# A decoder layer whose first tile projects x before its root is known

**Profile.** The page is one execution under the profiler, slowest core; times in us unless marked ns, Lnnn a source line. Parts: engine busy times, 40 slices in busy tenths (PEclk is TensorE's granted clock), DMA queues, the critical chain, the costliest instruction groups (busy, mean ns, idle before and its releaser), DMA issues.

```text
span 2513.7 us, 40465 instructions
## 1 busy us (share of the span) xinstructions
PE 2490.9 (99%) x16196; PEld 2429.8 (97%) x16196; DVE 1548.6 (62%) x2494; ACT 1257.6 (50%) x1964; POOL 180.3 (7%) x523
## 2 busy tenths in 40 slices
PE   9999999999999999999999999999999999999999
PEld 8889999989999999999999999999999999999999
DVE  7668765556665454666545466654546664647865
ACT  5455554555444455444445544444555444556554
POOL 4201000100000010000001000000100000010000
PEclk9999999999999999999999999999999999999999
DMA  8555556554444656444465644446564444676665
GB/s 252 176 192 159 183 147 224 187 200 147 152 128 124 221 178 210 151 151 124 128 215 180 215 151 152 123 127 211 178 217 151 145 126 127 204 257 202 192 184 171
DMA packets 128250, 437.40 MB, mean 174 GB/s; under 512 B 13760, under 2 KB 23360, under 8 KB 127552
## 3 DMA queue, kind: packets, MB, share of 16 engines
q1 hardware_dynamic: 128064, 434.82, 53.9%
HBM read 403.48 MB, written 31.28 MB: 173 GB/s over the span
## 4 chain that ended last, share of the span: by engine, by line
PE 95%; DVE 2%; DMA 1%; ACT 1%; issue 1%; POOL 0%; SPq 0%; DVEq 0%; POOLq 0%; ACTq 0%
PE G L1721 29%; PE G L1722 28%; PE G L1723 28%; PE X L1773 2%; PE G L2014 1%; PE G L2015 1%; PE G L2016 1%; PE X L1831 1%; DMA stage<-in_w_up_units_dram 1%; PE X L1717 1%; DMA kept_lo<-w_lo 1%; DVE w_lo L1186 0%; PE X L1837 0%; PE X L1752 0%; PE X L1816 0%
## 5 line engine op out<-in xcount | busy, mean ns | idle before, releaser
L1721 PE MATMUL G<-h_hi,w_hi 128*128 128x384 f32 (+2 forms) x3072 | 998.6, 325 | 7.2 <-DVE w_lo L1186 4.0
L1722 PE MATMUL G<-h_hi,w_lo 128*128 128x384 f32 (+2 forms) x3072 | 988.4, 322 | 0.0
L1723 PE MATMUL G<-h_lo,w_hi 128*128 128x384 f32 (+2 forms) x3072 | 988.4, 322 | 0.0
L765 ACT ACTIVATE w_hi<-stage 128x1024 fp32r<-128x1024 f32 (+1 forms) x457 | 473.3, 1036 | 422.9 <-DMA stage<-in_w_up_units_dram 249.3
L1186 DVE TENSOR_TENSOR w_lo<-stage,w_hi 128x1024 fp32r<-128x1024 f32 (+1 forms) x457 | 546.4, 1196 | 133.6 <-ACT w_hi L765 133.2
L1721 PEld LDWEIGHTS G<-h_hi,w_hi 128*128 128x128 f32 x3072 | 580.2, 189 | 15.3 <-DVE w_lo L1186 5.2
L1722 PEld LDWEIGHTS G<-h_hi,w_lo 128*128 128x128 f32 x3072 | 580.1, 189 | 1.5
L1723 PEld LDWEIGHTS G<-h_lo,w_hi 128*128 128x128 f32 x3072 | 580.0, 189 | 0.0
L1721 PE MATMUL G<-y_hi,w_hi 128*128 128x384 f32 (+2 forms) x1056 | 341.3, 323 | 0.0
L1723 PE MATMUL G<-y_lo,w_hi 128*128 128x384 f32 (+2 forms) x1056 | 339.4, 321 | 0.0
L1722 PE MATMUL G<-y_hi,w_lo 128*128 128x384 f32 (+2 forms) x1056 | 339.3, 321 | 0.0
(11 more groups left out here) (236 smaller groups left out, 2712.8 us busy)
## 6 DMA issues: line engine op xcount, KB each, us to landing
stage<-in_w_up_units_dram SPq DMA_DIRECT2D x264, 512.0 KB, 3.6
w_lo<-kept_lo SPq DMA_DIRECT2D x145, 512.0 KB, 4.8
stage<-in_w_down_units_dram SPq DMA_DIRECT2D x96, 448.0 KB, 3.3
w_whole<-in_w_in_units_dram SPq DMA_DIRECT2D x72, 512.0 KB, 3.8
stage<-in_w_down_units_dram SPq DMA_DIRECT2D x48, 512.0 KB, 3.5
w_hi<-kept_hi SPq DMA_DIRECT2D x40, 512.0 KB, 3.7
w_whole<-in_w_gate_units_dram SPq DMA_DIRECT2D x33, 512.0 KB, 3.9
kept_lo<-w_lo SPq DMA_DIRECT2D x32, 512.0 KB, 5.2
```

The source lines that it names most:

```text
L765: act.activation(w_hi[s][:, 0:parts, :], whole[:, 0:parts, :], ACT.Copy).then_inc(hi_made, 1)
L1721: pe.matmul(ps[:, 0:w], l_hi, r_hi[:, 0:w], start=start, stop=False)
L1722: pe.matmul(ps[:, 0:w], l_lo, r_hi[:, 0:w], start=False, stop=False)
L1723: return pe.matmul(ps[:, 0:w], l_hi, r_lo[:, 0:w], start=False, stop=stop)
```

**Old kernel.**

- median of three runs: 2515.27 us
- profiled execution: its own time / its span: 2515.53 / 2513.7 us
- TensorE matmul busy: 2490.9 us (99%)
- TensorE weight load busy: 2429.8 us (97%)
- VectorE busy: 1548.6 us (62%)
- ScalarE busy: 1257.6 us (50%)
- GpSimd busy: 180.3 us (7%)
- chain that ended last, share of TensorE: 95%

**Reference program.**

```python
h = rmsnorm(x, g_pre_mix)                       # x * rsqrt(mean(x*x) + EPS) * gain
z, q, k, v, glow, og = jnp.split(h @ w_in, SPLIT_IDX, axis=-1)
gk = jax.nn.log_sigmoid((glow @ w_gk2 + b_gk2)) / 16
pool_out = pool_mixer(z, ...)                   # windows of 2, 4, 8, 16 tokens
gla_out = gla_mixer(q, k, v, gk, og, ...)       # gated linear attention, RMSNorm of each head
x = x + rmsnorm(concat(pool_out, gla_out) @ w_o, g_post_mix)
x = x + rmsnorm(conv_ffn(rmsnorm(x, g_pre_ffn)), g_post_ffn)
x = x + (p @ w_ple) * sigmoid(x @ w_ple_gate)
```

**Patch.** In the first tile units 0 to 3 (two of k, two of q) take the halves of `x * gain` instead of those of `h`; when their banks are emptied, now by VectorE, the root is multiplied in. The low-rank gate takes x itself with weights scaled by the gains, and runs among the blocks of units 0 and 1. `h` and its halves are made later, two blocks at a time beside units 1 to 4, for the value units and those after them. The first transfers are ordered anew, and the samples' states load later. In tile two (t = 1) the heads' roots are spread over their rows by a full-precision matmul of `rms_heads`, as in the first tile, without splitting them into halves on VectorE first.

```diff
@@ transfers
-            load_first_x()
+            load_first_x(0)
+            load_first_x(1)
+            sp.dma_start(const[:, 0:C_GK], packed[:, 0:C_GK]).then_inc(const_loaded, 16)
+            load_first_x(2)
             load_unit(0)
-            sp.dma_start(const[:, 0:C_GK], packed[:, 0:C_GK]).then_inc(const_loaded, 16)
+            load_first_x(3)
             load_unit(1)
...
+                if (kind, m) == ("in", 9) and t == 0:
+                    for b in range(2):
+                        sg = state_gla[0].rearrange("b (d h) k v -> h k b d v", h=2)[b]
+                        sp.dma_start(S_s[head_rows(b), :, :, :], sg).then_inc(s_loaded, 16)
@@ ScalarE
+            def raw_split(m):
+                act.wait_ge(first_x_loaded[m // 2], 16)
+                act.wait_ge(const_loaded, 16)
+                act.activation(raw_hi[:, m, :], xr[0][:, m, 0:width(0)], ACT.Copy,
+                               scale=gains[:, 0, m:m + 1]).then_inc(raw_hi_made, 1)
...
-            for m in range(KD):
+            for m in range(4):
                 square_x(0, m)
+            raw_split(0)
+            raw_split(1)
+            for m in range(4, KD):
+                square_x(0, m)
+            make_hi(0)
+            raw_split(2)
+            raw_split(3)
             act.wait_ge(built, 4)
             root_x(0)
-            make_hi(0)
-            for m in range(KD):
-                h_split(0, m)
-                if m == 1:
-                    make_hi(1)
-            make_hi(2)
-            copy_glow(0)
+            raw_split(4)
+            raw_split(5)
+            make_hi(1)
+            raw_split(6)
+            raw_split(7)
...
+                    if t == 0 and 1 <= m <= 4:
+                        h_split(0, 2 * m - 2)
+                        h_split(0, 2 * m - 1)
@@ VectorE
+            def raw_rest(m):
+                dve.wait_ge(raw_hi_made, m + 1)
+                dve.scalar_tensor_tensor(raw_lo[:, m, :], xr[0][:, m, 0:width(0)], gains[:, 0, m:m + 1],
+                                         exact(raw_hi[:, m, :]), ALU.mult, ALU.subtract).then_inc(raw_lo_made, 1)
...
+            def evacuate_raw(m):
+                w = width(0)
+                b, _n = out_bank((0, "in", m))
+                dve.wait_ge(*x_rooted.at(0))
+                dve.wait_ge(*tick((0, "in", m)))
+                if m < 2:
+                    last = dve.tensor_tensor(kT[:, m, 0:w], G[b][:, 0:w], rms_x[:, 0:w], ALU.mult)
+                else:
+                    last = dve.scalar_tensor_tensor(qT[:, m - 2, 0:w], G[b][:, 0:w], KDIM ** -0.5, rms_x[:, 0:w],
+                                                    ALU.mult, ALU.mult)
+                last.then_inc(emptied[b], 1)
+
+            def two_h(m):
+                norm_x(0, m)
+                norm_x(0, m + 1)
+                h_rest(0, m)
+                h_rest(0, m + 1)
...
+            for m in range(1, 4):
                 add_x(0, m)
-            dve.wait_ge(const_loaded, 16)
-            norm_x(0, 0)
-            for m in range(1, KD + 1):
-                if m < KD:
-                    norm_x(0, m)
-                if m in (1, 3):
-                    make_lo(m // 2)
-                h_rest(0, m - 1)
+            raw_rest(0)
+            raw_rest(1)
+            for m in range(4, KD):
+                add_x(0, m)
+            make_lo(0)
+            for m in range(2, 6):
+                raw_rest(m)
+            make_lo(1)
+            raw_rest(6)
+            raw_rest(7)
+            scale_glow_weights()
...
+                    if t == 0 and m == 0:
+                        norm_glow()
                     if t == 0 and m == 1:
+                        evacuate_raw(0)
+                        least_gate(0)
                         make_lo(n + 2)
+                        two_h(0)
+                        dve.wait_ge(built, 9)
+                        sum_gate(0)
+                        evacuate_raw(1)
+                    if t == 0 and 2 <= m <= 4:
+                        if m > 2:
+                            evacuate_raw(m - 1)
+                        two_h(2 * m - 2)
...
-                    if u:
+                    if u > 1:
                         split_rms_rows(u)
@@ TensorE
-                pe.wait_ge(*(rms_rows_made if t else heads_rooted).at(t))
+                pe.wait_ge(*(rms_rows_made if t > 1 else heads_rooted).at(t))
...
-                    if t:
+                    if t > 1:
                         last = pe.matmul(X[x][:, 0:width(t)], pair_rows[r, :], rms_rows[r, 0:width(t)], start=True, stop=True)
                     else:
                         last = pe.matmul(X[x][:, 0:width(t)], first_rows[r, :], rms_heads[r, 0:width(t)], start=True, stop=True)
...
+            def first_x_block(k):
+                if k == KD - 1:
+                    make_glow(0)
...
+                        if t == 0:
+                            pe.wait_ge(*h_lo_made.at(0, k))
...
-            units_by_block(0, 2, h_hi, h_lo, h_lo_made.at, 2, warm=20)
-            pe.wait_ge(tables_loaded, 16)
-            make_glow(0)
+            units_by_block(0, 2, raw_hi, raw_lo, raw_ready, 4, first_x_block, warm=4)
             make_gk(0)
...
+                    elif t == 0 and 2 <= m < 4:
+                        whole_unit(n, raw_hi, raw_lo)
```

More of the change, by code:

```diff
@@ L233, in hybrid_layer @@
         g_past = own("g_past", [P, 2, NF])
+        w_glow_raw = own("w_glow_raw", [P, KD, 32])
         g_state = own("g_state", [P, NSEQ, 2, NF])
@@ L294, in hybrid_layer @@
         h_first = at("h_first", [P, KD, 256 + NS], A_at)
+        raw_hi = at("raw_hi", [P, KD, 256 + NS], out_at, F32R)
+        raw_lo = at("raw_lo", [P, KD, 256 + NS], out_at + 4 * KD * (256 + NS), F32R)
+        assert out_at + 2 * 4 * KD * (256 + NS) <= A_at
         first = Space(xg_at, 2 * KD * TM)
@@ L369, in hybrid_layer @@
         x_squared, x_added = signal("x_squared", KD), signal("x_added", KD - 1)
+        raw_hi_made, raw_lo_made = sem("raw_hi_made"), sem("raw_lo_made")
+        glow_weights_scaled = sem("glow_weights_scaled")
         x_high_made, x_low_made = signal("x_high_made", [0] + [1] * LAST), signal("x_low_made", [0] + [1] * LAST)
@@ L372, in hybrid_layer @@
         h_hi_made, h_lo_made = signal("h_hi_made", KD), signal("h_lo_made", KD)
-        glow_made, glow_copied, gk_made = signal("glow_made"), signal("glow_copied"), signal("gk_made")
+        glow_made, glow_copied, gk_made = signal("glow_made"), signal("glow_copied", [0] + [1] * LAST), signal("gk_made")
+        first_glow_copied = sem("first_glow_copied")
         gk_abs_read, gk_logged, gk_min_made = signal("gk_abs_read"), signal("gk_logged"), signal("gk_min_made")
@@ L389, in hybrid_layer @@
         heads_spread = signal("heads_spread")
-        rms_high_made, rms_rows_made = signal("rms_high_made", [0] + [1] * LAST), signal("rms_rows_made", [0] + [1] * LAST)
+        rms_high_made, rms_rows_made = signal("rms_high_made", [0, 0] + [1] * (LAST - 1)), signal("rms_rows_made", [0, 0] + [1] * (LAST - 1))
         head_scaled, heads_gated = signal("head_scaled", HEADS), signal("heads_gated")
@@ L552, in store_y, with load_first_x @@
                 y_stored.did(sp.dma_start(of_tile(y_feat, t, KD)[:, first:last, :], y_out[:, first:last, 0:width(t)]), t, a)
[L554 to L557, removed]
-            load_first_x()
+            def load_first_x(a):
+                two = slice(2 * a, 2 * a + 2)
+                sp.dma_start(xr[0][:, two, 0:width(0)], of_tile(x_feat, 0, KD)[:, two, :]).then_inc(first_x_loaded[a], 16)
+            load_first_x(0)
+            load_first_x(1)
+            sp.dma_start(const[:, 0:C_GK], packed[:, 0:C_GK]).then_inc(const_loaded, 16)
+            load_first_x(2)
             load_unit(0)
-            sp.dma_start(const[:, 0:C_GK], packed[:, 0:C_GK]).then_inc(const_loaded, 16)
+            load_first_x(3)
             load_unit(1)
@@ L564, in _ @@
             load_unit(2)
+            for n in range(3, SLOTS):
+                load_unit(n)
             sp.dma_start(z_in[:, :], z_feat[:, :]).then_inc(states_loaded, 16)
             sp.dma_start(g_state[:, :, :, :], g_feat[:, :, :, :]).then_inc(states_loaded, 16)
[L567 to L571, removed]
             for n in range(SLOTS, len(UNITS)):
                 t, kind, m = UNITS[n]
+                if (kind, m) == ("in", 9) and t == 0:
+                    for b in range(2):
+                        sg = state_gla[0].rearrange("b (d h) k v -> h k b d v", h=2)[b]
+                        sp.dma_start(S_s[head_rows(b), :, :, :], sg).then_inc(s_loaded, 16)
                 if (kind, m) == ("down", 20) and t < LAST:
@@ L676, in _ @@
                 np_, zw = prompt(t), 16 + prompt(t) + (24 * NSEQ if small(t) else 0)
-                if t:
-                    pool.wait_ge(*tick((t - 1, "down", 3 * KD - 1)))
+                pool.wait_ge(*tick((t - 1, "down", 3 * KD - 1) if t else (0, "in", 3)))
                 for n in range(4):
@@ L791, in square_x @@
```

(72 more changed lines are left out.)

**Effect.** New time over old: 1.0018, so close to no change.

| | before | after |
|---|---|---|
| median | 2515.33 us (2511.83 to 2519.84, 20 runs) | 2519.43 us (2515.57 to 2526.32, 20 runs) |
| profiled execution: its own time / its span | 2515.53 / 2513.7 us | 2515.68 / 2514.0 us |

The ratio is 1.0018, with a 95% interval of 1.0011 to 1.0024: 4.1 us slower. The profiled execution after is the second fastest of its 20 and differs from that of before by 0.15 us only, so the median has to be explained from more than this one profile.

A forecast was written before the change was run, and what follows sets the result against it. The prediction took TensorE, 99% busy, to bound the kernel; value units 3 us late, less about 0.8 us won in tile two, were netted as 2.4 us slower, less a little absorbed later: 2517.3 us, range 2511.5 to 2522.5.

The forecast's parts named there:

- the lead: First tile: gate's matmuls end at about 23.9 us instead of 26.8, not kept; were 3 us to survive, 2511.5 us.
- The start: First tile: first two units wait for x, gains and first weight halves, not the root; first product some 2 us earlier.
- the queue: VectorE, first tile: from 24.9 us, work up to the fourth weight remainder ends at 35; third value bank near 40 us.
- the 3 us of lag: First tile: value units, waiting for the fourth weight remainder and their third bank, expected 3 us late.
- The spread: Tile two: no 2.1 us wait for split rows, but spreads some 1.7 us against 0.5; about 0.8 us won.
- the little to be absorbed: After the lag: a little of the net 2.4 us slowdown absorbed later; no separate size given.

**Why the prediction's mechanism was right and its sum too small.**

The forecast was 2517.3 us, 2.0 us over before, within 0.2%; measured were 2519.43 us, 4.1 us over, inside the range of 2511.5 to 2522.5.

- **Main cause of the measured outcome.** In the first tile VectorE's queue got the norms and remainders of `h` and the four k and q evacuations between the low-rank gate's matmuls and the value units, so TensorE waits 4.0 us there, and the third of the value units' banks is opened 2.7 us later than before. This loses the lead and makes unit 8, the first unit behind the value units, start 2.76 us later than before; the pause also lowers TensorE's granted clock. With 17 idle matmuls in the pause, and the queue untouched, the kernel took 2515.86 us, 1.0 us over before instead of 4.1. So 2.5 to 3 us of the loss came with the unfilled pause, and about 1 us is queue less spread.
- **The start was forecast rightly.** The gate's matmuls were put at 23.9 us and ended at 23.4, against 26.8 before.
- **So was the queue.** The fourth weight remainder was put at 35 us and the third value bank near 40; they came at 34.35 and 39.1, and the 3 us of lag were 2.76. With twelve operations taken off the queue (the root left out of k and q, the low halves of `h` replaced by copies), unit 8 started at 54.83 us, as it did before. A bank's evacuation that could have run at once waits behind two norms, two remainders and a weight remainder. The Trainium skill ("TensorE: Matmul & The Clock Gate", section "Architectural detail: the array is 16× 32×32, not 1× 128×128") says that VectorE takes its queue strictly in order; the trace agrees, the q evacuation at 38.59 us is for a unit that TensorE had finished before its pause at 30.4 us.
- **Two slips of reading and adding.** The value units did not begin at 34.1 us in the kernel before: that row is their second product, the first stood at 33.66 us. And 3 us late less 0.8 us won make 2.2 us, not the 2.4 of the forecast's sum.
- **The spread was mis-sized.** The prediction took 1.7 us for the full-precision spreads, from 1.45 us of the first tile, and so 0.8 us won. That row stood in a stretch (105 to 110 us) with a granted clock of 0.50. At full clock the spreads of tile two took 0.86 us, and the trace shows 1.5 us won. The spread alone, in the kernel before, brought 2513.75 us, 1.1 us less than before, with an interval that reaches past none.
- **What the sum lacks: a term for the clock.** "2.4 us slower, less a little absorbed later" prices the pause as waiting time alone. Behind the pause the granted clock was at 0.50, the lower of its two levels (1.2 GHz): value matmuls took 0.63 us instead of 0.40. The Trainium skill (the same page, section "Part 1: The HAM clock gate (the "warmup" mystery)") says that "the default state is throttled, and activity releases the throttle"; the rows behind the pause agree, 0.60 and then, with matmuls running, 0.97 in the next 4 us, but the low stretch at 66 to 70 us, which two profiles have with TensorE busy throughout, came without a pause. Four sets of executions with this pause (the change twice, the change without its spread, the kernel before with 4 us of idle VectorE work) had a mean granted clock of 0.9954 to 0.9957; the kernel before and three kernels without the pause had 0.9969 to 0.9976. What that is worth can be estimated from 31 executions of the kernel before: their median was 2516.87 us in the seven with a granted clock of 0.996, 2515.31 us in the fifteen with 0.997 and 2513.85 us in the five with 0.998, about 1.5 us for 0.001. The 0.0014 to 0.0017 that the change lies below before are then 2.1 to 2.6 us. As for the little to be absorbed, the last tile's short waits gave back up to 1.8 us in some profiles and took up to 1.1 us more in others.
- **Some luck was in it.** The spread's gain was put 0.7 us too small and the clock was left out. The two errors pull opposite ways, so the forecast came nearer than its terms.
- **What stays open.** The profiles of this first tile don't show the 2.5 to 3 us. From the start of the value units to that of unit 8 the whole change took 23.25 and 23.75 us in its two profiles and the change without its spread 23.70 us; with the pause filled it took 23.27 us. So the slow matmuls cost 0 to 0.5 us there, since the third bank had to be waited for anyway. The second profile of the change (2518.03 us) and that with the pause filled (2515.59 us) part only behind 2150 us, in short waits of the last tile. The three profiles with this first tile are among the faster executions of their kernels (2515.68, 2518.03 and 2519.45 us, where the medians are 2519.43, 2518.68 and 2519.83). That filling the pause wins time is shown by the medians; that it does so through the clock is argued from the mean clocks, and where the slower executions lose the rest was not seen in a trace. The change's first 20 runs and the filled pause were measured on different chips, as ratios 1.0018 (1.0011 to 1.0024) and 1.0006 (0.9997 to 1.0015), whose intervals overlap a little; on one chip the change without its spread and the filled pause lie 3.97 us apart, 1.1 to 1.5 of them the spread's.

**What to carry to other kernels.**

Before work is moved off the path, count what the receiving engine's queue holds between the last thing that the bottleneck gives it and the next thing that the bottleneck needs: here each duration was in the profile, and the sum gave the lag to 0.3 us. A pause of TensorE costs its length and, where no other wait hides them, the slow matmuls behind it (2.5 us in the kernel before with a pause put in, 0 to 0.5 us in the change); if it can't be removed, idle matmuls into a free bank fill it (here 2.5 to 3 us of the median won for 17 of them). One profile can miss this cost: the change's first one was 0.15 us over that of before, its median 4.1 us. And look at the granted clock of the stretch before a duration is taken over from it.

**What was not expected of the hardware.**

- A single pause of 4.0 to 4.2 us came with a granted clock of 0.50 in the matmuls behind it in all four profiles that had one, while pauses of 1.74 and 0.59 us in the first tile, and that of 2.1 us before the spreads in tile two of the kernel before (granted clock 1.00 from 485 to 495 us), did not. A pause is not the only thing that a fall follows: in the profiles of the spread alone and of the lighter queue the granted clock fell to 0.57 and below between 66 and 70 us, with TensorE busy for 10.00 of 10 us, and the lag grew by 1.5 us in each.
- How long the clock stayed low differed between executions of the same first tile: 0.60 and 0.97 in the stretches 34 to 38 and 38 to 42 us in one, 0.50 and 0.83 in another, 0.50 and 0.72 in a third. The changed kernel's times spread over 10.8 us in 20 executions and 5.9 us in 11, those of before over 8.0 us in 20; with the pause filled they spread over 4.5 us in 11 (2513.9 to 2518.39).
